# Moving the block line-up of a banded convolution from GpSimd to ScalarE, with more of the band spreading on VectorE

## The chip, the cores and the metric

The kernel runs on all 8 cores of one Trainium2 chip. Each core takes one prompt sequence (2048 tokens) and 16 of the 128 sample sequences (64 tokens). The metric is the device time of the slowest core in microseconds (us). Three runs of the kernel before gave 1510.84, 1512.85 and 1514.83 us, a median of 1512.85 us.

## The reference

One layer of a hybrid decoder: a convolution branch and a Mamba-2 branch share one input projection, and their gated sum goes through an output projection. What matters here is the convolution branch (1024 channels, 31 taps):

```python
u = conv_val * jax.nn.sigmoid(conv_glu)
u, new_conf_buf = causal_dwconv(u, conf_buf, conf_dw_w, conf_dw_b)
u = jax.nn.silu(layernorm(u, conf_ln_g, conf_ln_b)) * jax.nn.silu(conv_gate)
```

`causal_dwconv` is a depthwise convolution over time: every channel has its own 31 taps.

## The kernel before, in words

Each engine runs its own program in order, and semaphores tie them together. A list `ORDER` (lines 337 to 349), written out by hand, sets the sequence of pieces in the convolution part. TensorE, ScalarE and VectorE walk through the same list, each doing its share of a piece. GpSimd has a loop of its own (lines 1587 to 1593), and SyncE issues most transfers.

**Where u comes from.** A piece "vg" n (17 per half of the channels) is 16 matmuls of 512 columns on TensorE (line 502), a sigmoid on ScalarE (line 873) and a product on VectorE (line 1190, before it line 1187 or 1189 for the tail rows). SyncE writes the product to DRAM and reads it back in another order into `U4` (line 1811), 128 partitions (4 channels of a group by 32 time steps) by 82 time blocks by 128 channel groups.

**The convolution as banded matrices.** Channels are taken 4 at a time (a "group"; 128 groups in each half). Time is cut into 82 blocks of 32 steps. The convolution of a group is then two 128x128 matrices times 82 columns: one acts on the block itself and one on the block before it (lines 550 and 551). Each matrix holds four 32x32 bands on its diagonal. Eight groups make a piece "tp" z, and z runs from 0 to 31 (0 to 15 the first half of the channels, 16 to 31 the second). A piece tp z needs:

- the **spread** of its bands: the compact bands `Tc` (loaded by GpSimd's queue, line 1552, two buffers of four pieces each) are copied into the diagonal blocks of `Tx[z % 3]`. There are four copies of 32 partitions by 512 elements, two by VectorE (line 1200) and two by ScalarE (line 883);
- the **line-up** of its blocks: `U4[:, :, a:a + 8]` is copied into `U5[z % 2]` so that the 82 columns of a group are contiguous. GpSimd does this (line 1567): 128 partitions by 656 elements, each read 128 elements (256 bytes) after the last. It waits for tp z - 2 to be through with the buffer;
- then 16 matmuls of 82 columns each (lines 550, 551) into one of three PSUM banks, six groups to a bank;
- and `conv_out` (line 1213) on VectorE, which adds the bias and empties a bank into `Y4`. A bank can be filled again when the conv_out three banks earlier is done.

At a piece "tp" n VectorE and ScalarE first spread piece n + 2, and VectorE then empties the banks that piece n has filled.

**Two stretches interleave these pieces.** The first goes vg, tp, tp, vg, tp, tp and so on (vg 19 to 26 with tp 0 to 15). The second goes tp 16 to 31 with "gt" pieces between. A gt piece is 8 matmuls for the gate (line 570) and a silu on ScalarE (line 889). Between the stretches stand vg 27 to 33 and gt 0 to 5. After tp 31 VectorE takes 82 moments of the second half (line 1219) and TensorE sums them (line 578) for the layer norm. "ct" pieces are transposes of other data (line 532) with a copy on ScalarE (line 946).

```python
for j in range(8):
    ORDER += [("vg", 19 + j), ("tp", 2 * j), ("tp", 2 * j + 1)] + ([("ct", j)] if j < 2 else [])
ORDER += [("vg", 27 + j) for j in range(7)] + [("gt", j) for j in range(6)]
for j in range(16):
    ORDER += [("tp", 16 + j)] + [("gt", 6 + i) for i in range(9 * j // 16, 9 * (j + 1) // 16)]
```

Of the kernel before, what the change touches and what calls it, by code (L numbers as in the profile page):

```python
# [8 lines left out]
AF = mybir.ActivationFunctionType  # L9
# [63 lines left out]
def wid(k):  # L73
    return 512 if k < NB else 64
# [6 lines left out]
def build_pass(known):  # L81
# [9 lines left out]
    def ring(name, n):  # L91
        return [tally("%s%d" % (name, i), 16) for i in range(n)]
# [41 lines left out]
    def sb(name, shape, dtype, place):  # L134
        n = 1
        for d_ in shape[1:]:
            n *= d_
        off = (place[0] + 31) // 32 * 32
        place[0] = off + n * (4 if dtype == F32 else 2)
        assert place[0] <= 229344, (name, place[0])  # L140
        return nc.alloc_sbuf_tensor_at(name, list(shape), dtype, offset=off)[:]
# [80 lines left out]
    U4 = sb("U4", [128, 82, 128], BF16, [v0])  # L222
# [3 lines left out]
    U5 = [sb("U5%d" % i, [128, 8, 83], BF16, [RB0 + 12288 + 1344 * i]) for i in range(2)]  # L226
# [75 lines left out]
    pe_done, act_done, dve_done, pool_done = tally("pe_done"), tally("act_done"), tally("dve_done"), tally("pool_done")  # L302
# [3 lines left out]
    ud_out, u4_in, cs_in, up_out = ring("ud_out", 4), ring("u4_in", 3), tally("cs_in", 16), ring("up_out", 2)  # L306
# [128 lines left out]
    with nc.Block() as block:  # L435

        @block.tensor
        def _(e):
# [96 lines left out]

            def toep(z):
                h, a = divmod(8 * z, 128)
                e.wait_ge(*pool_done["ul", z])
                e.wait_ge(*dve_done["ex", z])
                e.wait_ge(*act_done["ex", z])  # L540
                for j in range(8):
                    G = a + j
                    n = 22 * h + G // 6
                    if G % 6 == 0:
                        if n >= 3:
                            e.wait_ge(*dve_done["tv", n - 3])
                        else:
                            e.wait_ge(*dve_done["dendd"])
                    out = ps[4 + n % 3][:, 82 * (G % 6):82 * (G % 6) + 82]
                    e.matmul(out, lhsT=Tx[z % 3][:, j, 0, :], rhs=U5[z % 2][:, j, 1:83], start=True, stop=False)  # L550
                    ins = e.matmul(out, lhsT=Tx[z % 3][:, j, 1, :], rhs=U5[z % 2][:, j, 0:82], start=False, stop=True)
                    if n in ends(z) and (G % 6 == 5 or G == 127):
                        ins.then_inc(*pe_done.up("tb", n))
                        if j == 7:
                            pe_done.also("tp", z)
                    elif j == 7:
                        ins.then_inc(*pe_done.up("tp", z))
# [292 lines left out]
        def _(e):  # L850
# [17 lines left out]
            def glu(n):  # L868
                np_ = rows(tile(n)[1])[1]
                e.wait_ge(*pe_done["vg", n])  # L870
                if n >= 2:
                    e.wait_ge(*dve_done["u", n - 2])
                e.activation(out=sgl[n % 2][0:np_, :], in_=ps[2 * (n % 2) + 1][0:np_, :], func=AF.Sigmoid).then_inc(*act_done.up("sgl", n))

            def spread(z):

                e.wait_ge(*tc_in[z // 4 % 2][z // 4])
                e.wait_ge(*pool_done["zero"])
                if z >= 3:
                    e.wait_ge(*pe_done["tp", z - 3])  # L880
                for c in (2, 3):
                    r = slice(32 * c, 32 * c + 32)
                    ins = e.activation(out=Tx[z % 3][r, :, :, r], in_=Tc[z // 4 % 2][r, 8 * (z % 4):8 * (z % 4) + 8], func=AF.Copy)
                ins.then_inc(*act_done.up("ex", z))

            def gate(m):
                c, k = divmod(m, 5)
                e.wait_ge(*pe_done["gt", m])
                e.activation(out=v[:, GO[c], blk(k)], in_=ps[m % 4][:, 0:wid(k)], func=AF.Silu).then_inc(*act_done.up("gt", m))
# [39 lines left out]
            for kind, n in ORDER:  # L929
                if kind == "vg":  # L930
                    glu(n)
                elif kind == "ada":
                    if n in (9, 15):
                        row(4 + n // 12)
                elif kind == "cq":
                    e.wait_ge(*pe_done["cq"])
                    e.activation(out=ecv, in_=v3(ps[5], 16), func=AF.Exp)
                    e.activation(out=cdv, in_=v3(ps[7], 16), func=AF.Exp)
                    e.activation(out=e_s, in_=ps[6][0:64, 32:64], func=AF.Exp).then_inc(*act_done.up("ec"))
                    e.wait_ge(*dve_done["dendd"])  # L940
                    e.activation(out=dendv, in_=dendv, func=AF.Exp).then_inc(*act_done.up("dend"))
                    e.activation(out=dend_s, in_=dend_s, func=AF.Exp).then_inc(*act_done.up("dend_s"))
                elif kind == "ct":
                    e.wait_ge(*pe_done["ct", n])
                    w = (1024, 512)[n]
                    e.activation(out=cst.rearrange("p a b q -> p (a b q)")[:, 1024 * n:1024 * n + w], in_=psb(7)[:, 0:w], func=AF.Copy).then_inc(
                        *act_done.up("cst", n))
                elif kind == "tp":
                    if n + 2 < 32:
                        spread(n + 2)  # L950
                elif kind == "gt":
                    gate(n)
                elif kind == "stat":
                    e.wait_ge(*dve_done["var"])
                    e.activation(out=mst[:, 1, :], in_=mst[:, 2, :], func=AF.Ln, bias=epsb).then_inc(*act_done.up("lnv"))
                    e.wait_ge(*act_done["lnv"])
                    e.activation(out=mst[:, 1, :], in_=mst[:, 1, :], func=AF.Exp, scale=-0.5).then_inc(*act_done.up("rstdv"))
                elif kind == "ln":
                    ln(n)
# [175 lines left out]
        def _(e):  # L1135
# [56 lines left out]
            def spread(z):  # L1192

                e.wait_ge(*tc_in[z // 4 % 2][z // 4])
                e.wait_ge(*pool_done["zero"])
                if z >= 3:
                    e.wait_ge(*pe_done["tp", z - 3])
                for c in (0, 1):
                    r = slice(32 * c, 32 * c + 32)
                    ins = e.tensor_copy(out=Tx[z % 3][r, :, :, r], in_=Tc[z // 4 % 2][r, 8 * (z % 4):8 * (z % 4) + 8])  # L1200
                ins.then_inc(*dve_done.up("ex", z))
# [319 lines left out]
        def _(e):  # L1521
# [26 lines left out]
            def fetch_t(i):  # L1548
                if i >= 2:
                    e.wait_ge(*dve_done["ex", 4 * (i - 2) + 3])  # L1550
                    e.wait_ge(*act_done["ex", 4 * (i - 2) + 3])
                e.dma_start(out=Tc[i % 2].rearrange("p a b c -> p (a b c)"), in_=w_tc[i]).then_inc(*tc_in[i % 2].up(i))

            def fetch_g(c):
                if c >= 4:
                    e.wait_ge(*pe_done["gt", 5 * (c - 4) + 4])
                e.dma_start(out=wgt[c % 4], in_=w_gt[GO[c]]).then_inc(*gt_in[c % 4].up(GO[c]))

            def line_up(z):

                if z % 16 == 0:
                    for t in u4_in:
                        e.wait_ge(*t[z // 16])
                if z >= 2:
                    e.wait_ge(*pe_done["tp", z - 2])
                a = 8 * (z % 16)
                e.tensor_copy(out=U5[z % 2][:, :, 1:83], in_=U4[:, :, a:a + 8].rearrange("p b g -> p g b")).then_inc(*pool_done.up("ul", z))  # L1567

            for k in range(4):
                rms(k, 128)  # L1570
            for j in range(2):
# [1 line left out]
            for h in range(2):  # L1573
                e.dma_start(out=ud[h, :, :, 64:82, :].rearrange("c t b g -> (c t) (b g)"),
                            in_=st_cs[h].rearrange("c t b g -> (c t) (b g)")).then_inc(*cs_in.up(h))
# [8 lines left out]
            ins.then_inc(*pool_done.up("zero"))  # L1584
            for c in range(4):
                fetch_g(c)
            for z in range(32):
                line_up(z)
                if z % 4 == 3 and z < 24:
                    fetch_t(z // 4 + 2)  # L1590
                if z == 17:
                    fetch_g(4)
                if z == 25:
                    fetch_g(5)
            e.wait_ge(*dve_done["ex", 31])
            e.wait_ge(*act_done["ex", 31])
            e.wait_ge(*pe_done["tp", 31])
# [119 lines left out]
            for n in range(-1, 33):  # L1717
                for s in range(8):
                    if 0 <= n < 32:
                        if s % 2 == 0:  # L1720
                            decayed(n, s // 2)
                        if n % 4 == 3 and s == 0:
                            g = n // 4
# [54 lines left out]
        def _(e):  # L1778
# [28 lines left out]
            def read_u(h, part):  # L1807
                a, b = ((0, 48), (48, 64), (64, 82))[part]
                if h:
                    e.wait_ge(*pool_done["ul", 15])  # L1810
                e.dma_start(out=U4[:, a:b, :], in_=ud[h, :, :, a:b, :].rearrange("c t b g -> (c t) b g")).then_inc(*u4_in[part].up(h))

            def written(*ns):
# [79 lines left out]
            for n in range(0, 33):  # L1893
                g, b = divmod(n, 4)
# [180 lines left out]
```

## Time and profile before

| | |
|---|---|
| median of the runs | 1512.85 us |
| the profiled execution, its own time | 1511.81 us |
| its span on the slowest core (core 6) | 1509.7 us |
| spans of the eight cores | 1497.0 to 1509.7 us |
| busy: TensorE, VectorE, ScalarE, GpSimd | 89%, 51%, 50%, 38% |

The profiled execution has its own time (1511.81) and, inside it, the span from first to last instruction of the slowest core (1509.7). Busy shares are of that span. A view by windows gives busy microseconds of each engine in a stretch. "Idle before" is how long the engine stood still ahead of an instruction and what ended it.

### The profile page before, as it was taken

What the parts mean: (1) busy time and instruction counts of PE and PEld (TensorE: products, weight loads), DVE (VectorE), ACT (ScalarE), POOL (GpSimd) and SP (SyncE); (2) the same over time, 40 slices, a digit from 0 to 9 for tenths busy, and PEclk for the clock granted to TensorE, in tenths of its full rate; (3) what the DMA queues carried; (4) which work ended last, traced back from release to release, by engine and by line L of the source; (5) the groups of instructions that cost most, each with busy time, mean ns of one, the idle gap of its engine ahead of it and who ended that gap; (6) DMA issues with size and microseconds to landing.
All of it is one profiled execution on the core that took longest, in us unless ns stands there. A gap on an engine that the chain in (4) does not pass through costs nothing.

```text
span 1509.7 us, 29156 instructions; the slowest of 8 cores (1497.0 to 1509.7 us)
## 1 busy us (share of the span) xinstructions
PE 1348.7 (89%) x8604; PEld 666.9 (44%) x8604; DVE 775.6 (51%) x1511; ACT 750.8 (50%) x1476; POOL 571.9 (38%) x605
## 2 busy tenths in 40 slices
PE   5486889885889999999999999999998999999997
PEld 2243444543544444444444444444443444444443
DVE  1251586867225756667575676857666112111133
ACT  1242552645646667667676767767665111111143
POOL 1010340500045555465564556556463001222255
PEclk9798999897899999999999999999999999999999
DMA  9929646232321524526153262513324823223146
GB/s 281 252 30 138 132 74 157 45 57 42 112 49 30 126 62 96 125 52 159 28 119 90 71 149 52 140 42 91 93 58 102 259 43 98 43 52 68 22 160 245
DMA packets 125519, 152.64 MB, mean 101 GB/s; under 512 B 29374, under 2 KB 105406, under 8 KB 121242
## 3 DMA queue, kind: packets, MB, share of 16 engines
q1 hardware_dynamic: 112410, 104.70, 23.1%
q0 software_dynamic: 12960, 46.08, 18.7%
q8 instruction: 78, 1.28, 0.4%
q14 instruction: 71, 0.58, 0.1%
HBM read 155.76 MB, written 43.95 MB: 132 GB/s over the span
## 4 chain that ended last, share of the span: by engine, by line
PE 68%; DVE 7%; DMA 6%; issue 6%; POOL 6%; ACT 5%; SPq 1%; DVEq 0%; ACTq 0%; POOLq 0%
PE ps L649 17%; PE ps L786 11%; PE ps L789 7%; PE ps L645 5%; PE ps L502 5%; PE ps L844 4%; PE ps L570 3%; DMA xt<-xp 3%; DMA ud<-ust 2%; PE ps L682 2%; POOL Dg L1615 1%; PE ps L752 1%; PE ps L457 1%; POOL yg L1745 1%; DVE bst L1219 1%
## 5 line engine op out<-in xcount | busy, mean ns | idle before, releaser
L649 PE MATMUL ps<-hT,rb 128*128 128x512 bf16 x1536 | 365.6, 381 | 26.1 <-ACT xact L978 15.9
L649 PEld LDWEIGHTS ps<-hT,rb 128*128 128x128 bf16 x1536 | 136.4, 98 | 215.1 <-issue 78.4
L1060 ACT ACTIVATE sgc<-ps 128x512 f32<-128x512 f32 (+1 forms) x80 | 40.8, 522 | 234.3 <-PE ps L789 231.3
L502 PE MATMUL ps<-wv,hT 128*128 128x512 bf16 (+1 forms) x544 | 126.3, 393 | 13.5 <-DVE ust L1190 13.5
L645 PE MATMUL ps<-xpad,Dg 128*128 128x512 bf16 x512 | 122.7, 382 | 6.1 <-POOL xpad L1623 4.5
L1634 POOL TENSOR_TENSOR Hd<-HT,dt_all 128x256 f32<-128x256 f32 x128 | 87.8, 686 | 100.9 <-DVE HT L1359 100.6
L1740 POOL TENSOR_TENSOR xdtd<-xdt,dt_all 128x1024 bf16<-128x1024 bf16 x32 | 60.9, 1902 | 169.9 <-DVE xdt L1484 169.9
L1355 DVE TENSOR_TENSOR ytmp<-ps,dt_all 128x256 f32<-128x256 f32 x128 | 54.0, 422 | 134.0 <-PE ps L699 132.4
L786 PE MATMUL ps<-yn,rc 128*128 128x512 bf16 x512 | 115.7, 379 | 0.0
L1347 DVE SCALAR_TENSOR_TENSOR MT<-ps,cbm 128x512 bf16<-128x512 f32 x128 | 87.7, 686 | 53.1 <-ACT ps L988 46.4
L973 ACT ACTIVATE xpad<-ps 128x512 bf16<-128x512 f32 x128 | 76.3, 596 | 62.0 <-PE ps L649 50.0
L1454 DVE TENSOR_TENSOR sgc<-ps,sgc 128x512 f32<-128x512 f32 (+1 forms) x40 | 23.2, 597 | 147.0 <-ACT sgc L1060 147.0
L978 ACT ACTIVATE xact<-ps,KF 128x512 bf16<-128x512 f32 x128 | 83.6, 687 | 18.0 <-PE ps L645 8.8
L1760 POOL TENSOR_TENSOR merged<-merged,sgc 128x512 bf16<-128x512 bf16 (+1 forms) x40 | 40.0, 1010 | 130.2 <-DVE sgc L1454 130.2
L502 PEld LDWEIGHTS ps<-wv,hT 128*128 128x128 bf16 (+1 forms) x544 | 54.2, 101 | 79.5 <-issue 23.3
L1745 POOL TENSOR_TENSOR yg<-yg,zs 128x1024 f32<-128x1024 f32 x32 | 68.0, 2125 | 31.3 <-DVE yg L1372 31.3
L988 ACT ACTIVATE ps<-ps 128x512 f32<-128x512 f32 x128 | 74.0, 579 | 11.4 <-PE ps L682 10.7
L983 ACT ACTIVATE zs<-ps 128x512 bf16<-128x512 f32 x64 | 38.2, 597 | 80.7 <-PE ps L649 78.8
L786 PEld LDWEIGHTS ps<-yn,rc 128*128 128x128 bf16 x512 | 49.7, 98 | 58.5
L1567 POOL COPY U<-U 128x656 bf16<-128x656 bf16 x32 | 43.3, 1377 | 78.3 <-PE ps L570 36.1
L645 PEld LDWEIGHTS ps<-xpad,Dg 128*128 128x128 bf16 x512 | 45.0, 97 | 62.9 <-issue 17.8
L1065 ACT ACT_TABLE_LOAD x55 | 70.6, 1283 | 1.0
(259 smaller groups left out, 2587.8 us busy)
## 6 DMA issues: line engine op xcount, KB each, us to landing
h0f<-st_h SPq DMA_DIRECT2D x64, 256.0 KB, 4.5
o_hs<-h0f SPq DMA_DIRECT2D x64, 256.0 KB, 2.8
wa<-w_ada SPq DMA_DIRECT2D x12, 1024.0 KB, 15.8
rb<-w_wg POOLq DMA_DIRECT2D x8, 1536.0 KB, 11.4
xt<-xp SPq DMA_DIRECT2D x16, 512.0 KB, 20.5
h0T<-st_hT POOLq DMA_DIRECT2D x32, 256.0 KB, 4.7
ynd<-ynst SPq DMA_DIRECT2D x32, 256.0 KB, 2.2
yn<-ynd SPq DMA_DIRECT2D x4, 2048.0 KB, 21.3
```

The costliest lines, as they stand in the source:

```text
L502: ins = e.matmul(ps[2 * (n % 2) + j][0:np_, :], lhsT=hT[:, kc, a:a + np_], rhs=w[:, j, kc, :], start=(kc == 0), stop=(kc == 7))
L645: ins = e.matmul(bank, lhsT=Dg[:, j, tap, :], rhs=xpad[u % 2][:, j, tap:tap + 512], start=(tap == 0), stop=(tap == 3))
L649: ins = e.matmul(bank, lhsT=w[:, kc, c0_:c0_ + 128], rhs=hT[:, kc, blk(s)], start=(kc == 0), stop=(kc == 7))
L786: e.matmul(bank, lhsT=w[:, cc, :], rhs=rhs, start=(cc == 0), stop=(cc == nk - 1))
L789: ins = e.matmul(bank, lhsT=w[:, nk + kc, :], rhs=hT[:, kc, blk(k)], start=(kc == 0), stop=(kc == 7))
L973: e.activation(out=xpad[u % 2][:, j, 3:515], in_=bank, func=AF.Copy).then_inc(*act_done.up("ev", "p", u, j))
L978: e.activation(out=xact[u % 2][:, j, :], in_=bank, func=AF.Silu, bias=prm[:, col:col + 1]).then_inc(*act_done.up("ev", "c", u, j))
L988: e.activation(out=ps[5 + c % 2], in_=ps[5 + c % 2], func=AF.Exp).then_inc(*act_done.up("E", n))
L1065: e.activation(out=wrm[:, j:j + 1], in_=epsb, func=AF.Exp if j else AF.Silu).then_inc(*act_done.up("wrm", n, j))
L1347: e.scalar_tensor_tensor(out=MT[c % 2], in0=v3(ps[5 + c % 2], 4), scalar=1.0, in1=cbm[:, c:c + 1, :].broadcast_to([128, 4, 128]), op0=ALU. ...
L1634: e.tensor_tensor(out=hq(Hd), in0=hq(HT[u // 4 % 2]), in1=bch(cdv, u, c, 64), op=ALU.mult).then_inc(*pool_done.up("Hd", n))
L1745: e.tensor_tensor(out=yg[(n - 1) % 2], in0=yg[(n - 1) % 2], in1=zs[(n - 1) % 2], op=ALU.mult).then_inc(*pool_done.up("yg", n - 1))
```

## The change

ScalarE does the line-up in place of GpSimd, with the same access patterns. At a piece tp n it lines up piece n + 2, right after its part of the spread. Pieces 0 and 1 are lined up after the sigmoid of vg 19, pieces 16 and 17 ahead of the silu of gt 5. VectorE spreads three of the four partition groups and ScalarE one. GpSimd keeps only its transfers, which now follow each other with their own waits. TensorE and SyncE wait for ScalarE's line-up.

```diff
             def toep(z):
                 h, a = divmod(8 * z, 128)
-                e.wait_ge(*pool_done["ul", z])
+                e.wait_ge(*act_done["ul", z])
...
-                for c in (2, 3):
+                for c in (3,):
                     r = slice(32 * c, 32 * c + 32)
                     ins = e.activation(out=Tx[z % 3][r, :, :, r], in_=Tc[z // 4 % 2][r, 8 * (z % 4):8 * (z % 4) + 8], func=AF.Copy)
                 ins.then_inc(*act_done.up("ex", z))
+
+            def line_up(z):
+                if z % 16 == 0:
+                    for t in u4_in:
+                        e.wait_ge(*t[z // 16])
+                if z >= 2:
+                    e.wait_ge(*pe_done["tp", z - 2])
+                a = 8 * (z % 16)
+                e.activation(out=U5[z % 2][:, :, 1:83], in_=U4[:, :, a:a + 8].rearrange("p b g -> p g b"), func=AF.Copy).then_inc(
+                    *act_done.up("ul", z))
...
                 if kind == "vg":
                     glu(n)
+                    if n == 19:
+                        line_up(0)
+                        line_up(1)
...
                 elif kind == "tp":
                     if n + 2 < 32:
                         spread(n + 2)
+                    if n < 14 or 16 <= n < 30:
+                        line_up(n + 2)
                 elif kind == "gt":
+                    if n == 5:
+                        line_up(16)
+                        line_up(17)
                     gate(n)
...
-                for c in (0, 1):
+                for c in (0, 1, 2):
                     r = slice(32 * c, 32 * c + 32)
                     ins = e.tensor_copy(out=Tx[z % 3][r, :, :, r], in_=Tc[z // 4 % 2][r, 8 * (z % 4):8 * (z % 4) + 8])
...
-            for z in range(32):
-                line_up(z)
-                if z % 4 == 3 and z < 24:
-                    fetch_t(z // 4 + 2)
-                if z == 17:
-                    fetch_g(4)
-                if z == 25:
-                    fetch_g(5)
+            for i in range(2, 6):
+                fetch_t(i)
+            fetch_g(4)
+            fetch_t(6)
+            fetch_t(7)
+            fetch_g(5)
...
             def read_u(h, part):
                 a, b = ((0, 48), (48, 64), (64, 82))[part]
                 if h:
-                    e.wait_ge(*pool_done["ul", 15])
+                    e.wait_ge(*act_done["ul", 15])
```

## Rows read from the trace of the kernel before

**Rows 1.** Pieces of the chain of waits, second stretch and after: start, us, what.
```profile
267.09 1.73 PE ps L570 x8
273.17 2.90 PE ps L570 x8
302.21 15.96 DVE bst L1219 x82
```

**Rows 2.** Busy by windows: PE, PEld, DVE, ACT, POOL, clock, DMA share, GB/s.
```profile
184.00:227.00 43.00, 35.83 (x341) 20.52 (x339) 33.84 (x58) 23.92 (x38) 18.12 (x16) 0.96 0.45 74
266.00:302.00 36.00, 28.91 (x329) 17.96 (x327) 31.84 (x48) 22.72 (x38) 20.25 (x18) 0.86 0.29 46
```

**Rows 3.** What TensorE waited for, 175 to 320: us in total, times, longest.
```profile
PE ps L550 <- DVE Y L1213: 13.3, 12, 2.3
```

**Rows 4.** Groups by line and form, 170 to 320: busy us, mean ns.
```profile
L1567 POOL COPY U<-U 128x656 bf16<-128x656 bf16 x32 | 43.3, 1377 | 78.3 <-PE ps L570 36.1 <-PE ps L551 28.6 <-DMA U<-ud 13.6
L1200 DVE COPY Tx<-Tc 32x512 bf16<-32x512 bf16 x64 | 39.5, 618 | 0.5
L883 ACT ACTIVATE Tx<-Tc 32x512 bf16<-32x512 bf16 x62 | 38.8, 626 | 1.1
L1213 DVE TENSOR_TENSOR Y<-ps,KA 128x492 f32<-128x492 f32 x42 | 27.1, 668 | 14.3 <-PE ps L551 13.5
```

**Rows 5.** VectorE's timeline, second stretch: start, us, line.
```profile
275.40 0.57 DVE L1200 COPY Tx<-Tc 32x512 bf16<-32x512 bf16 x2
277.31 2.75 DVE L1200 COPY Tx<-Tc 32x512 bf16<-32x512 bf16 x2
```

**Rows 6.** GpSimd's timeline, the same time.
```profile
277.27 2.65 POOL L1567 COPY U<-U 128x656 bf16<-128x656 bf16 x2 [2.63 <-PE ps L551]
```

**Rows 7.** Windows of line 1200 alone: VectorE busy (count), clock, DMA.
```profile
184.00:227.00 43.00, 17.51 (x31) 0.96 0.45 74
266.00:302.00 36.00, 19.26 (x26) 0.86 0.29 46
```

**Rows 8.** Short windows around changes of TensorE's clock, columns as rows 2.
```profile
203.00:210.00 7.00, 4.87 (x50) 2.82 (x48) 6.46 (x12) 4.15 (x7) 3.04 (x3) 1.00 0.61 105
268.00:273.00 5.00, 2.18 (x36) 1.60 (x35) 4.91 (x7) 4.23 (x7) 3.10 (x3) 1.00 0.61 68
273.00:278.00 5.00, 5.00 (x46) 2.94 (x44) 4.19 (x8) 1.79 (x3) 2.07 (x2) 0.66 0.43 80
```

**Rows 9.** ScalarE's groups by form, whole span: copies of 512 and 1024 elements.
```profile
L946 ACT ACTIVATE cst<-ps 128x1024 bf16<-128x1024 bf16 x1 | 1.0, 1025 | 0.0
L946 ACT ACTIVATE cst<-ps 128x512 bf16<-128x512 bf16 x1 | 0.6, 597 | 0.6 <-PE ps L532 0.6
```

**Rows 10.** TensorE's timeline, first stretch: a pair without waits, two of five waits.
```profile
195.91 0.20 PE L550 MATMUL ps<-U,Tx 128*128 128x82 bf16 x1
...
197.12 3.62 PE L502 MATMUL ps<-wv,hT 128*128 128x512 bf16 x16
...
201.64 0.20 PE L550 MATMUL ps<-U,Tx 128*128 128x82 bf16 x1 [0.45 <-DVE Y L1213]
...
209.60 0.20 PE L550 MATMUL ps<-U,Tx 128*128 128x82 bf16 x1 [2.08 <-DVE Y L1213]
```

**Rows 11.** DMA issue of Tc by GpSimd at 280.7: KB, us to landing.
```profile
Tc<-w_tc POOLq DMA_DIRECT2D x1, 512.0 KB, 6.9
```

**Rows 12.** Timeline of all engines at the start of the first stretch.
```profile
179.83 0.20 PE L550 MATMUL ps<-U,Tx 128*128 128x82 bf16 x1
180.13 1.28 ACT L873 ACT_TABLE_LOAD   x1 [1.78 <-PE ps L502]
181.42 0.60 ACT L873 ACTIVATE sgl<-ps 128x512 f32<-128x512 f32 x1
183.00 0.61 PE L532 MATMUL ps<-KB,cpt 128*128 128x128 bf16 x8 [1.13 <-DVE cpt L1307]
183.44 3.62 PE L502 MATMUL ps<-wv,hT 128*128 128x512 bf16 x16
```

More of the change, by code:

```diff
@@ L1557, in fetch_g @@
                 e.dma_start(out=wgt[c % 4], in_=w_gt[GO[c]]).then_inc(*gt_in[c % 4].up(GO[c]))
[L1559 to L1567, printed above, removed]
             for k in range(4):
```

## The prediction

> **What bounds the kernel now.** I read the chain of waits first. TensorE carries 68% of it, so a change on other engines pays only where TensorE waits for them. Of what the diff touches, the chain passes the tp pieces. Where tp 31 ends, it goes over VectorE's 82 moments, 16 us long, with nothing between [rows 1]. So a microsecond won before tp 31 moves all that follows. Then I read what TensorE waited for between 175 and 320 us: 13.3 us in 12 waits on VectorE's emptying of PSUM banks (line 1213) [rows 3]. Busy time by windows says who is behind: from 266 to 302 us VectorE is busy 31.8 of 36.0 us, TensorE 28.9 at a mean clock of 0.86, ScalarE 22.7 and GpSimd 20.3 [rows 2]. VectorE sets the pace there, and less clearly from 184 to 227.
>
> VectorE's own lines say why. Its two spread copies take 0.57 us together in one place and 2.75 in another [rows 5]. The slow pair lies exactly beside two line-ups of GpSimd [rows 6], and the other slow ones do so too. Over both stretches a copy costs 618 ns on average [rows 4], where 283 ns is the quiet price (half of 0.57). So GpSimd's line-up bounds the kernel though GpSimd is idle half the time: it holds up VectorE.
>
> There is a second loss. TensorE is busy only 2.2 of 5 us from 268 to 273, and the next 5 us run at a granted clock of 0.66, with stretches at 1.2 GHz; after 203 to 210, with 4.9 of 7 us busy, no fall followed [rows 8]. A gate piece takes 2.90 us there in place of 1.73 [rows 1]. There are three such falls in the second stretch. With the tp pieces beside it I put one at 1.7 us.
>
> **Removed.** All 32 line-ups of GpSimd, 43.3 us [rows 4]. On GpSimd itself this is worth nothing, being beside other work. Its value is VectorE's: 26 spread copies from 266 to 302 take 19.3 us [rows 7]. Three quiet copies for each of the 13 pieces are 39 x 0.283 = 11.0 us. VectorE then needs 31.8 - 19.3 + 11.0 = 23.6 us in the second stretch, against 31.8.
>
> **Added to ScalarE.** A spread copy goes (626 ns [rows 4]), a line-up comes. No row shows ScalarE reading SBUF at a stride of 256 bytes. Low end: its copies of 512 and 1024 elements take 597 and 1025 ns, 0.836 ns for an element [rows 9]. From the 626 ns of its own SBUF copy, 144 more elements give 0.75 us. High end: GpSimd's 1.38 us for the very pattern [rows 4]. I take 0.75, since the nearest row is the same engine, type and memory, and keep 1.38 for the range. In the second stretch (spreads 18 to 31, 14 pieces) ScalarE needs 22.7 - 14 x 0.63 + 14 x 0.75 = 24.4 us.
>
> The Trainium skill has a rule that speaks against this choice (SBUF — State Buffer, the note on cachelines): consecutive accesses run at full bandwidth only within a 16-byte line and pay a penalty on each new one, and here every element opens a new line. No run shows it for ScalarE; it is the second rival below.
>
> **The second stretch, summed.** TensorE needs 16 pieces of 0.6 us (a pair takes 1.21 [rows 10]), 7 full gates of 1.73 and two small ones, some 22.2 us. ScalarE needs 24.4, VectorE 23.6. All three lean on each other, but the order holds up: in a period of two tp pieces and a gate, ScalarE has 0.6 + 2 x (0.63 + 0.75), with gaps 3.4 us, and TensorE 2.9. ScalarE becomes the bound. With 0.9 us for TensorE's last piece and the last bank, and 0.8 for starting behind the two line-ups ahead of gt 5, the stretch takes 26.1 us where it took 36.0: -9.9. TensorE would be 85% busy, more than from 203 to 210, after which no fall came [rows 8], so I expect none of the three falls of the clock; their 5 us are part of the 9.9, since ScalarE alone paces now.
>
> **New waits.** A line-up waits for tp z - 2 in ScalarE's queue. Behind it stand the next sigmoid or silu, and for these VectorE's product waits. In the first stretch a period is 3.45 + 1.2 us on TensorE and 3.4 on ScalarE, so 1.2 us of cover is left; at 1.38 us a line-up it would be gone. The bands' transfer takes 6.9 us [rows 11], and its two buffers leave four pieces, 6.8 us at the new pace: late by a few tenths at pieces 24 and 28. For this and for the coupling I add 1.0 us.
>
> **The first stretch.** Its start gets worse. Line-ups 0 and 1 were ready before TensorE asked (piece 0 ran from 179.8), and what held the next vg was the transposes behind the split of line 1307, at 183.0 [rows 12]. Now ScalarE must first end the sigmoid of vg 19 (182.0), so piece 0 starts at 182.9 and piece 1 at 183.65; with 0.6 for it and 0.6 for the transposes, the vg follows at 184.85 in place of 183.44: +1.4. The split itself loses its slow neighbour, but is no longer last. Later, of five waits for VectorE, the two short ones (like 201.64) go, and with them the same delay once more in the pair: 2 x 0.8 = -1.6. The three long ones (like 209.60) stay: they follow the chain vg, sigmoid, product, spread, bank, in which the spread changes from 0.98 to 0.85 us twice and from 0.57 to 0.85 once, together +0.0. Net -0.2. TensorE idles 2.9 us at 180, so a fall of its clock may come there: half of 1.7, +0.8.
>
> **Edits at nothing.** GpSimd's fetches of bands and gate weights are no longer queued behind line-ups and wait only for their buffers. The next weights leave the queue some 10 us earlier, and nothing reads them before 420. SyncE's read of the second half waits for ScalarE's line-up 15 instead, long before the data is written. ScalarE and VectorE's earlier spreads 0 and 1 lie beside TensorE's vg 17 and 18.
>
> **Sum.** -9.9 + 1.0 - 0.2 + 0.8 = -8.3 us. The profiled execution had 1511.8 us (span 1509.7 and 2.1 around it), so 1503.5; the median of the runs is 1.0 higher, so 1504.5.
>
> **Rivals.** *First, the clock keeps falling* although ScalarE paces: two or three falls stay. A period at 1.2 GHz costs TensorE 5.1 us against 3.4. That gives back 3 x 1.7: 1509.6. For it: TensorE still waits in each period. Against it: [rows 8]. *Second, the stride doubles ScalarE's element time.* A line-up is then 0.75 + 0.55 = 1.3 us. The second stretch has 16 on the path and the start of the first two more: 18 x 0.55 = +9.9, so 1514.4, no change. Every 0.1 us of a line-up costs 1.8 us, and the gain is gone at 1.21. The Trainium skill's note on cachelines (SBUF — State Buffer) would lead here. For it: GpSimd needs 2.1 ns for an element of this copy. *Third, slower:* ScalarE's line-up costs what GpSimd's does, 1.38 us, and its queue is the new bound. ScalarE then needs 33 us in the second stretch, TensorE idles a third of it, and the clock falls as before, now with ScalarE's silus late too. 18 x 0.63 = 11.3 and 1.7 for a fall: 1517.5. It decides from 1.45 us a line-up without a fall, from 1.36 with one. *Fourth, VectorE's copies stay slow with GpSimd quiet:* 39 x 0.62 = 24.2 us for 19.3 makes the second stretch 5 us longer, 1519. Rows 5 and 6 speak against it.
>
> **How the numbers follow.** Forecast 0.52; clock rival 0.09; doubled element 0.27; the third 0.09; the fourth 0.03. The forecast's own range is 1500.5 to 1508.5 (falls of the clock, the coupling, 0.1 us of a line-up either way). The range of 8 in 10 reaches over the doubled element: 1500.5 to 1515.5. A measurement tells 0.3%, 4.5 us, from no change. Faster takes the forecast and a part of the clock rival, 0.55. Same has the rest of that and the doubled element, 0.34. Slower has the last two, 0.11.
>
> **What the changed profile would show.** Line 1200 at about 283 ns for each of 96 copies. ScalarE's line-up near 0.75 us (this is the number that decides). The moments starting near 292 us instead of 302. TensorE's waits for line 1213 between 266 and 292 all but gone, a clock near 1.00 there, and ScalarE busy over nine tenths. The vg after the first transposes at about 184.9. The prediction is wrong if the line-up exceeds 1 us, if copies beside a quiet GpSimd stay above 400 ns, or if gates of 2.9 us are still seen.

## The result

The changed kernel takes 1515.52 us (median of 12 runs) against 1512.42 us for the kernel before in the same session. One of the 12 ran at 1553 us, with four cores at a lower granted clock, and such slow runs are left out of every ratio; the other 11 lie between 1512.54 and 1518.93. The ratio is 1.0023, with a 95% interval of 1.0013 to 1.0032: by the ratio 3.5 us slower. On the 1512.85 us of the prediction that is 1516.3 us, where 1504.5 was forecast with a range up to 1515.5.

The profiled execution took 1514.65 us. Its slowest core is core 0, where that of before was core 6. First the groups by line and form from 170 to 320 us, as in [rows 4], with TensorE's line 550, and last that line in the kernel before:

```profile
L893 ACT ACTIVATE U<-U 128x656 bf16<-128x656 bf16 x32 | 42.4, 1332 | 1.5 <-PE ps L532 0.5 <-PE ps L551 0.3
L1218 DVE COPY Tx<-Tc 32x512 bf16<-32x512 bf16 x96 | 26.9, 280 | 2.4 <-DMA Tc<-w_tc 1.5
L883 ACT ACTIVATE Tx<-Tc 32x512 bf16<-32x512 bf16 x30 | 18.7, 625 | 0.7
L550 PE MATMUL ps<-U,Tx 128*128 128x82 bf16 x256 | 23.9, 204 | 19.6 <-ACT U L893 7.8 <-DVE Y L1231 7.6 <-DVE Tx L1218 3.7
L550 PE MATMUL ps<-U,Tx 128*128 128x82 bf16 x256 | 24.4, 204 | 14.8 <-DVE Y L1213 13.3 <-ACT v L889 0.7 <-DVE cpt L1305 0.5
```

VectorE's 96 copies take 280 ns each, the quiet price; before, 64 copies took 618. The line-up takes 1332 ns on ScalarE, not 750. TensorE waits 19.6 us ahead of line 550 where it waited 14.8, of which 13.3 for VectorE's emptying [rows 3]. The line-up now releases 7.8 us of it and the emptying 7.6; the 3.7 us put down to line 1218 belong to the line-up as well, as shown below.

The windows of [rows 2], now of core 0, columns as there:

```profile
184.00:227.00 43.00, 37.19 (x349) 21.89 (x349) 26.70 (x67) 34.08 (x38) 1.66 (x4) 0.92 0.44 72
266.00:302.00 36.00, 26.84 (x326) 16.54 (x325) 22.96 (x59) 34.49 (x41) 2.18 (x4) 0.95 0.48 69
```

In the second stretch VectorE fell from 31.8 to 23.0 us (23.6 was forecast) and ScalarE rose from 22.7 to 34.5 of 36. The bound has changed engines. One period of ScalarE's timeline shows it:

```profile
278.58 0.57 ACT L899 ACTIVATE v<-ps 128x512 bf16<-128x512 f32 x1
279.18 0.62 ACT L883 ACTIVATE Tx<-Tc 32x512 bf16<-32x512 bf16 x1
279.83 1.33 ACT L893 ACTIVATE U<-U 128x656 bf16<-128x656 bf16 x1
281.19 0.62 ACT L883 ACTIVATE Tx<-Tc 32x512 bf16<-32x512 bf16 x1
281.84 1.33 ACT L893 ACTIVATE U<-U 128x656 bf16<-128x656 bf16 x1
283.06 0.59 ACT L899 ACTIVATE v<-ps 128x512 bf16<-128x512 f32 x1
```

From silu to silu it is 4.5 us without a gap, where 3.4 was forecast. Of what the prediction named, four things came: the 280 ns, VectorE's 23 us, ScalarE busy over nine tenths, and few waits for the emptying of banks in the second stretch (1.2 us from 266 to 304 us, before 6.4). The size of the line-up, which was to decide, did not come, nor did the clock near 1.00, the moments at 292 us and the vg at 184.9. The chain of waits crosses to the moments at 303.6 us:

```profile
279.80 1.73 PE ps L570 x8
287.25 2.47 PE ps L570 x8
303.56 15.96 DVE bst L1237 x82
```

A gate piece of 2.47 us is there again: on this core one fall of the clock stands where core 6 of the kernel before had three. The window around it, columns as [rows 8]:

```profile
284.00:289.00 5.00, 3.53 (x38) 2.28 (x35) 4.08 (x11) 4.88 (x7) 0.54 (x1) 0.66 0.70 131
```

The three falls were those of the slowest core alone. In windows of 2 us from 264 us to the moments, five of the other seven cores of the kernel before had one fall and two had none. In the changed kernel five cores have one and three have none.

The start of the first stretch, ScalarE's timeline and then TensorE's:

```profile
182.90 0.60 ACT L873 ACTIVATE sgl<-ps 128x512 f32<-128x512 f32 x1
183.39 2.52 ACT L893 ACTIVATE U<-U 128x656 bf16<-128x656 bf16 x2
```

```profile
185.16 0.20 PE L550 MATMUL ps<-U,Tx 128*128 128x82 bf16 x1 [3.70 <-DVE Tx L1218]
...
187.36 1.06 PE L532 MATMUL ps<-KB,cpt 128*128 128x128 bf16 x8
188.21 4.32 PE L502 MATMUL ps<-wv,hT 128*128 128x512 bf16 x16
```

TensorE stands 3.7 us before piece 0. The row names VectorE's copy as releaser, but a wait for several semaphores is put down to whichever looks last; of the three things piece 0 waits for, the first line-up is the one that ran in that gap. Then the transposes take 1.06 us for 0.61 and the vg 4.32 for 3.62 [rows 12]: part of them ran at 1.2 GHz (the granted clock is 0.81 on average from 184 to 193 us).

Since the slowest core is another one in each profile, I also took the stages from the timelines of all eight cores. The table gives medians over the cores in us: from the sigmoid of vg 19 to that of vg 20, on to vg 27, and from the first silu of gt to the moments.

| kernel | vg 19 to 20 | vg 20 to 27 | first silu to moments | ratio of the time |
|---|---|---|---|---|
| before | 4.5 | 42.4 | 40.5 | 1 |
| changed | 9.8 | 43.3 | 41.6 | 1.0023 |
| line-up without the stride (ScalarE) | 8.6 | 43.3 | 34.9 | 0.9950 |
| four groups on VectorE | 10.1 | 43.9 | 38.0 | 1.0031 |
| line-up moved alone | 10.2 | 46.8 | 49.8 | 1.0123 |
| spread moved alone | 4.5 | 47.3 | 46.9 | 1.0066 |
| line-up on VectorE | 9.9 | 39.1 | 39.8 | 1.0005 |
| first two on GpSimd | 5.4 | 41.1 | 41.4 | 0.9992 |
| that, and four groups on VectorE | 4.2 | 45.6 | 37.6 | 0.9993 |
| first two on GpSimd, banks emptied first | 5.4 | 37.8 | 41.9 | 0.9965 |
| that, and four groups on VectorE | 4.1 | 39.2 | 37.6 | 0.9968 |
| before, banks emptied first | 4.3 | 38.6 | 42.6 | 0.9970 |
| before, line-up without the stride | 4.1 | 42.4 | 34.4 | 0.9941 |

In the row of before, core 6 is an exception: its last stage took 43.4 us, against 39.8 to 41.1 on the other seven. Each row of stages is one execution. The time after the moments, in code that no edit here touches, is 1203.8 to 1209.2 us in the median core of these kernels, so a few microseconds between two rows can be chance.

The stage from vg 20 to vg 27 is a mix of two kinds of cores, and the clock tells them apart. In the kernel before, the four cores without a fall in it took 41.5 to 41.7 us, three with one fall 43.1 to 43.3, and one with two falls 45.0. In the changed kernel two cores without a fall took 40.0, and six with two falls 43.2 to 43.4. A fall costs 1.6 or 1.7 us here. The first fall of core 0 and the same window of core 3, which has none:

```profile
196.00:200.00 4.00, 4.00 (x18) 1.57 (x15) 1.63 (x5) 1.81 (x2) 0.00 (x0) 0.57 0.11 18
196.00:200.00 4.00, 1.82 (x23) 1.13 (x21) 3.64 (x10) 3.40 (x5) 0.00 (x0) 1.00 0.24 42
```

### The profile page after: what moved, and what is told of

It is laid out like the page before. It is cut to its first block, busy times and chain, and to the rows that moved or that the text cites. A ratio compares the mean times of both kernels' runs of the same rounds, so it can differ in the third digit from the quotient of the medians.

```text
span 1513.1 us, 29156 instructions; the slowest of 8 cores (1499.6 to 1513.1 us)
## 1 busy us (share of the span) xinstructions
PE 1350.7 (89%) x8604; PEld 667.9 (44%) x8604; DVE 760.4 (50%) x1543; ACT 772.0 (51%) x1476; POOL 528.0 (35%) x573
## 4 chain that ended last, share of the span: by engine, by line
PE 68%; DMA 6%; ACT 6%; DVE 6%; issue 6%; POOL 5%; SPq 2%; DVEq 0%; ACTq 0%; POOLq 0%
PE ps L649 18%; PE ps L786 11%; PE ps L789 7%; PE ps L645 5%; PE ps L502 5%; PE ps L844 4%; DMA xt<-xp 3%; PE ps L570 2%; DMA ud<-ust 2%; PE ps L682 2%; POOL Dg L1621 1%; PE ps L752 1%; PE ps L457 1%; DMA rb<-w_c 1%; DVE bst L1237 1%
## 5 line engine op out<-in xcount | busy, mean ns | idle before, releaser
L502 PE MATMUL ps<-wv,hT 128*128 128x512 bf16 (+1 forms) x544 | 129.1, 399 | 14.8 <-DVE ust L1208 14.8
L1751 POOL TENSOR_TENSOR yg<-yg,zs 128x1024 f32<-128x1024 f32 x32 | 68.0, 2124 | 31.8 <-DVE yg L1390 31.8
L786 PE MATMUL ps<-v,rb 128*128 128x512 bf16 (+1 forms) x320 | 66.9, 354 | 3.2 <-DMA rb<-w_c 2.6
```

What stands on the lines that cost most here:

```text
L502: ins = e.matmul(ps[2 * (n % 2) + j][0:np_, :], lhsT=hT[:, kc, a:a + np_], rhs=w[:, j, kc, :], start=(kc == 0), stop=(kc == 7))
L786: e.matmul(bank, lhsT=w[:, cc, :], rhs=rhs, start=(cc == 0), stop=(cc == nk - 1))
L1751: e.tensor_tensor(out=yg[(n - 1) % 2], in0=yg[(n - 1) % 2], in1=zs[(n - 1) % 2], op=ALU.mult).then_inc(*pool_done.up("yg", n - 1))
```

## The experiments

The theory, A: the stride doubles ScalarE's time for an element, and this alone ate a gain that is otherwise real. The rivals: the gain was never there, or another part of the change costs.

**Run 1, the stride taken away.** The same number of elements is read as neighbours, so wrong channels and blocks are convolved.

```diff
-                e.activation(out=U5[z % 2][:, :, 1:83], in_=U4[:, :, a:a + 8].rearrange("p b g -> p g b"), func=AF.Copy).then_inc(
+                e.activation(out=U5[z % 2][:, :, 1:83], in_=U4.rearrange("p b g -> p (b g)")[:, 656 * (z % 16):656 * (z % 16) + 656].rearrange("p (g b) -> p g b", g=8), func=AF.Copy).then_inc(
```

> The changed kernel with one edit: ScalarE's line-up reads 656 neighbouring elements in place of elements 256 bytes apart (the kernel then convolves wrongly placed data; the amount of work is the same). Theory A, the stride doubled ScalarE's element time and that ate the gain: a line-up falls from 1.33 to about 0.75 us, and with 18 of them on the path the time falls by 0.58 x 18 = 10 us against the changed kernel, to a ratio of 0.995 to the kernel before. Rival B, quieting GpSimd is worth much less than the 8 us I summed, since TensorE, not VectorE, bounds most cores: the line-up is 0.75 us all the same, but the ratio stays between 0.998 and 1.000. Rival C, the price is one of ScalarE's write side or of a fight over SBUF: the line-up stays above 1.1 us and the time at 1.002.

The ratio is 0.9950 (0.9933 to 0.9968). The group by line, 170 to 320 us:

```profile
L893 ACT ACTIVATE U<-U 128x656 bf16<-128x656 bf16 x32 | 23.8, 749 | 4.9 <-DMA U<-ud 2.2 <-PE ps L532 1.1 <-PE ps L551 0.9
```

The line-up costs 749 ns, the 0.75 us of the forecast, and the time is what was forecast for it: 1512.85 x 0.995 = 1505.3 us against 1504.5. The two ratios differ by 0.0073, 11 us, for 0.58 us a line-up; 1.8 us for each 0.1 us would be 10.5. Rivals B and C fall: the price is the stride's, and the gain is there. That the sizes agree so well is partly chance. The stages of the table give 7.9 of the 11 us (1.2 at the start, the price of two line-ups, and 6.7 in the last); the other 3 lie ahead of the sigmoid of vg 19 (182.4 against 179.1 us in the median core), where both kernels do the same work. Nor does the stride alone eat the gain: without it the start still takes 8.6 us where the kernel before takes 4.5.

**Run 2, all four groups spread by VectorE.**

```diff
-            spread(0)
-            spread(1)
...
-                    if n + 2 < 32:
-                        spread(n + 2)
...
-                for c in (0, 1, 2):
+                for c in (0, 1, 2, 3):
```

> The changed kernel, but VectorE spreads all four groups and ScalarE none. Theory A (ScalarE's queue of sigmoid or silu, 2 spreads and 2 line-ups, 4.5 us in a period, is the bound in the second stretch): ScalarE's period falls to 3.3 us and VectorE's rises to 3.9, so the second stretch gets shorter by 0.5 us for each of 7 periods, some 3 us, ratio about 1.000. Rival B: TensorE or the chain vg, sigmoid, product, spread, bank is the bound; one copy more in it (0.28 us) costs as much as it saves, ratio 1.002 or above.

The last stage got 3.6 us shorter, as theory A has it. The ratio is 1.0031 (1.0019 to 1.0044) all the same, no better than the changed kernel, and that is rival B's number. The piece that A explains is there; in the whole time it is not seen, and the two intervals overlap. The two earlier stages took 0.9 us of it back. The rest is open; the tail after the moments was 1206.4 us in the median core, as in the changed kernel (1206.1), but 1212.5 on the slowest core.

**Run 3, the line-up moved alone.**

```diff
-                for c in (3,):
+                for c in (2, 3):
...
-                for c in (0, 1, 2):
+                for c in (0, 1):
```

> The line-up alone moves to ScalarE; the spreads stay two and two as in the kernel before. Theory A: ScalarE then needs 0.6 + 4 x 0.63 + 2 x 1.33 = 5.8 us in a period against 4.5 in the changed kernel, 1.3 us more for each of 7 periods of the second stretch and, beyond TensorE's 4.65, some 1.1 us for each of 8 periods of the first: 16 to 18 us slower than the changed kernel, ratio 1.013. Rival B (ScalarE is not the bound): within 5 us of the changed kernel, ratio 1.003 to 1.006.

The ratio is 1.0123 (1.0107 to 1.0139), A's number. The windows, columns as [rows 2]:

```profile
184.00:227.00 43.00, 36.24 (x338) 21.32 (x339) 20.39 (x47) 38.01 (x48) 1.61 (x3) 0.89 0.40 66
266.00:302.00 36.00, 26.13 (x257) 15.22 (x255) 14.37 (x36) 33.04 (x44) 2.15 (x4) 0.86 0.61 107
```

ScalarE is busy 33.0 of 36 us and VectorE only 14.4, and the kernel is the slowest of all. An engine freed beyond need gives nothing once another is full.

**Run 4, the spread moved alone** (the kernel before with the loops of the changed kernel: three groups on VectorE, one on ScalarE).

```diff
-                for c in (2, 3):
+                for c in (3,):
...
-                for c in (0, 1):
+                for c in (0, 1, 2):
```

> The kernel before with the other part alone: GpSimd lines up, VectorE spreads three groups and ScalarE one. Theory A (a VectorE copy waits out GpSimd's line-ups): line 1200 stays near 0.6 us a copy or somewhat less, VectorE's sum in the second stretch rises by 4 to 8 us, and the kernel is 4 to 8 us slower, ratio 1.003 to 1.005. Rival B (the slowing comes once for each pair of copies, not for each copy, so a third copy costs its quiet 0.28 us): ratio within 0.002 of 1, since ScalarE has room.

The ratio is 1.0066 (1.0050 to 1.0081), beyond the upper end of A. Beside GpSimd's line-up 96 copies cost 514 ns each:

```profile
L1200 DVE COPY Tx<-Tc 32x512 bf16<-32x512 bf16 x96 | 49.3, 514 | 0.9
L1567 POOL COPY U<-U 128x656 bf16<-128x656 bf16 x32 | 42.6, 1354 | 84.0 <-DMA U<-ud 54.6 <-PE ps L551 29.5
```

Against the 39.5 us of [rows 4] it is 9.8 us more for 32 copies, 306 ns for each: the third copy mostly costs its quiet price. The single copies show why. On the eight cores of the kernel before, 206 of the 512 copies took over 400 ns, and every one of them ended 0.14 to 0.16 us after a line-up of GpSimd had ended (as in [rows 5] and [rows 6]: 280.06 after 279.92). Copies that met no line-up took 282 ns in the median. In run 4 it is 205 of 768, with the same distance. So a copy that meets a line-up waits for its end, and the third copy of a piece hardly ever meets one more. That is the rival's mechanism, though not its conclusion: 16 copies of 0.306 us are 4.9 us for each stretch, and the stages grew by 4.9 and 6.4. VectorE had no room for them even at that price. So each part alone makes the kernel slower, and only together are they nearly neutral.

**Run 5, the price by stride.** For piece z the line-up reads at a stride of (1, 2, 4, 8, 16, 128, 6, 12)[z % 8] elements of 2 bytes.

```diff
+                a, st = 8 * (z % 16), (1, 2, 4, 8, 16, 128, 6, 12)[z % 8]
+                flat = U4.rearrange("p b g -> p (b g)")
+                src = U4[:, :, a:a + 8].rearrange("p b g -> p g b") if st == 128 else flat[:, 0:656 * st:st].rearrange("p (g b) -> p g b", g=8)
```

> The changed kernel, in which ScalarE's line-up reads its 656 elements at a stride of 1, 2, 4, 8, 16, 128, 6 and 12 elements (2 bytes each) for pieces z % 8 = 0 to 7; apart from the pieces at 128 it copies wrongly placed data. Theory A (a step, as the 16-byte line has it): about 0.75 us up to 6 elements (12 bytes) and 1.33 us from 8 elements (16 bytes) on, the same at 16 and at 128. Rival (the price grows with the share of elements that open a new line): 0.75 at 1, then rising over 2, 4 and 6 to 1.33 at 8. Rival (only very long strides cost): 0.75 up to 16.

ScalarE's timeline, pieces 2 to 10 in order, so strides of 4, 8, 16, 128, 6, 12, 1, 2 and 4 elements:

```profile
184.46 0.80 ACT L895 ACTIVATE U<-U 128x656 bf16<-128x656 bf16 x1 [0.53 <-PE ps L551]
185.93 1.38 ACT L895 ACTIVATE U<-U 128x656 bf16<-128x656 bf16 x1
191.19 1.38 ACT L895 ACTIVATE U<-U 128x656 bf16<-128x656 bf16 x1
193.82 1.31 ACT L895 ACTIVATE U<-U 128x656 bf16<-128x656 bf16 x1 [0.60 <-PE ps L551]
200.07 1.10 ACT L895 ACTIVATE U<-U 128x656 bf16<-128x656 bf16 x1
201.85 1.39 ACT L895 ACTIVATE U<-U 128x656 bf16<-128x656 bf16 x1
204.74 0.75 ACT L895 ACTIVATE U<-U 128x656 bf16<-128x656 bf16 x1
206.16 0.75 ACT L895 ACTIVATE U<-U 128x656 bf16<-128x656 bf16 x1
209.40 0.79 ACT L895 ACTIVATE U<-U 128x656 bf16<-128x656 bf16 x1
```

Up to 8 bytes the stride is free or nearly so (0.75 to 0.80 us). At 12 bytes it costs 1.10, and from 16 bytes on 1.31 to 1.40 over all pieces, at 256 bytes no more than at 16. The truth lies between the two first theories: not a single step, and flat on both sides of 12 bytes. The Trainium skill (SBUF — State Buffer, the note on cachelines) gives a line of 16 bytes and at least two hits in it for full bandwidth. By that, 8 bytes are free and 16 are not, and these rows agree: with two elements in each line the copy takes 0.8 us, with one 1.38. The same note puts the stride that costs nothing for bf16 at 8 elements; here 8 elements (16 bytes) take 1.38 us, and the measurement decides.

**Run 6, the line-up on VectorE** (it spreads one group, ScalarE three).

> The changed kernel with the line-up on VectorE; it spreads one group and ScalarE three. It measures VectorE's price for the same strided read. If VectorE doubles its element time as ScalarE does, the copy takes about 1.4 us, and with 1.6 us of emptying and 0.57 of spreads a period of the second stretch costs VectorE 5 us: as slow as the changed kernel or slower, ratio 1.003 to 1.006. If VectorE reads at one element a cycle whatever the stride, it takes 0.75 us and a period costs it 3.7, ScalarE 4.4: the second stretch as long as in the changed kernel, the start 1 us shorter, ratio 1.001.

```diff
-                for c in (0, 1, 2):
+                for c in (0,):
...
+                    if n < 14 or 16 <= n < 30:
+                        line_up(n + 2)
```

The ratio is 1.0005 (0.9991 to 1.0019). VectorE's group and TensorE's:

```profile
L1210 DVE COPY U<-U 128x656 bf16<-128x656 bf16 x32 | 28.3, 890 | 7.7 <-DMA U<-ud 7.7
L550 PE MATMUL ps<-U,Tx 128*128 128x82 bf16 x256 | 24.0, 205 | 17.0 <-ACT Tx L883 10.9 <-DVE Y L1223 4.4 <-ACT sgl L873 0.9
```

VectorE does the same strided copy in 0.89 us, two thirds of ScalarE's price and nearer to the 0.75 than to the 1.4 us that I had named. The start did not get 1 us shorter (9.9), while the stage from vg 20 to vg 27 fell to 39.1, which I had not expected. TensorE now waits for ScalarE's spreads. Of the three engines VectorE is the cheapest for this copy, but it has the least room.

**Run 7, pieces 0 and 1 lined up by GpSimd; run 8, that with four groups on VectorE.**

```diff
-                    if n == 19:
-                        line_up(0)
-                        line_up(1)
...
+            line_up(0)
+            line_up(1)
             for i in range(2, 6):
                 fetch_t(i)
```

> The changed kernel, but GpSimd lines up pieces 0 and 1, as in the kernel before. Theory: the start of the first stretch (sigmoid of vg 19 to that of vg 20) takes 9.8 us in the changed kernel and 4.5 in the kernel before, because line-ups 0 and 1 stand behind that sigmoid; it falls back to about 5, and the ratio goes from 1.0023 to 0.999. Rival: the start is bound by something else as well (the transposes of ct, the clock); less than 2 us come back, ratio 1.001 to 1.002.

> Both at once: GpSimd lines up pieces 0 and 1, VectorE spreads all four groups. If the two add (second stretch 3.6 us shorter as in the run with four groups on VectorE, start 5 us shorter), the ratio is 0.996 to 0.998. If the shorter second stretch is lost again as in that run alone, 0.999 to 1.000.

Run 7 gives 0.9992 (0.9976 to 1.0008): the first stage falls from 9.8 to 5.4 us, as expected. Run 8 gives 0.9993 (0.9977 to 1.0010), short of the 0.996 to 0.998 of two gains that add. The last stage is 4 us shorter and the time is not. Here the table says where it went: the stage from vg 20 to vg 27 takes 45.6 us for 41.1. Part of it is the clock. The core without a fall took 42.4, one with a single fall 44.2, and the six others 45.6 to 46.1. In run 7 four cores without a fall took 40.3 or 40.4. So with the fourth copy the stage is about 2 us longer without any fall, and the falls are the rest; that the copy brings them on is not shown.

**Runs 9 to 11, VectorE empties banks before it spreads.** Run 9 is run 7 with this edit, run 10 is run 8 with it, run 11 the kernel before with nothing but this edit.

```diff
-                    if n + 2 < 32:
-                        spread(n + 2)
                     for b in ends(n):
                         conv_out(b)
+                    if n + 2 < 32:
+                        spread(n + 2)
```

> The changed kernel with GpSimd lining up pieces 0 and 1, and VectorE emptying the banks of piece n before it spreads piece n + 2 in place of after. Theory: TensorE's long waits for line 1213 (about 2.2 us, three in the first stretch) have 0.87 us of spread in them, which goes: 2.6 us in the first stretch and 1 to 2 in the second. From 0.999 (the run with GpSimd's first two) to 0.996 to 0.997. Rival: VectorE's spreads are then late themselves, since they stand behind the wait for the bank's end; no gain, 0.999 or above.

> The same with all four groups spread by VectorE. The second stretch was 3.6 us shorter with four groups (38.0 against 41.6 us from the first silu to the moments). With the order turned it should be near 36, and the kernel at 0.994 to 0.996, if nothing in the first stretch takes it back; 0.997 to 0.999 if VectorE's 1.13 us of spreads are late there.

> The kernel before (GpSimd lines up, spreads two and two) with only VectorE's order turned. Theory: the gain of the order belongs to VectorE's chain and not to ScalarE's line-up, so it comes here too: three waits shorter by 0.98 us and some of the second stretch, 0.997. Rival: copies slowed by GpSimd stand behind the emptying now and hold up the pieces instead, 1.000.

The ratios are 0.9965 (0.9952 to 0.9977), 0.9968 (0.9943 to 0.9993) and 0.9970 (0.9945 to 0.9995). The gain is in the first stretch: 41.1 to 37.8 us in run 9, 42.4 to 38.6 in run 11. There the long waits stand [rows 10], and they get shorter. What TensorE waited for from 186 to 230 us, on core 6 of the kernel before and on core 6 of run 11:

```profile
PE ps L550 <- DVE Y L1213: 6.9, 5, 2.3
PE ps L550 <- DVE Y L1213: 3.2, 3, 1.3
```

The other cores have 6.8 or 6.9 and 3.1 to 3.4. Between cores without a fall of the clock the gain is 2.5 us in run 9 (40.3 to 37.8; 2.6 was expected) and 3.0 in run 11 (41.6 to 38.6; three times 0.98 was expected). The rest is falls that did not come: in run 11 no core has one in this stage. The second stretch gains nothing (41.4 to 41.9, 40.5 to 42.6), so that half of the theory fell. Run 10 fell short too: its last stage took 37.6 us, not 36, and the ratio is above the 0.994 to 0.996 expected and no better than that of run 9. TensorE's group in run 9:

```profile
L550 PE MATMUL ps<-U,Tx 128*128 128x82 bf16 x256 | 23.5, 202 | 14.7 <-ACT U L893 7.0 <-DVE Y L1228 6.8 <-ACT sgl L873 0.3
```

Run 9 beats both kernels (1507.63 us where the kernel before took 1513.52). But run 11 is as good within the intervals without moving the line-up at all.

**Run 12, the kernel before with GpSimd's stride taken away** (the edit of run 1 in GpSimd's copy, so wrong channels and blocks again).

> The kernel before, in which GpSimd's line-up reads 656 neighbouring elements (wrongly placed data, the same amount). If GpSimd's copy doubles its element time for the stride as ScalarE's does, it falls from 1.38 to about 0.75 us, VectorE's copies lose half of their slowing (from 618 to some 450 ns) and the kernel gains about 4 us, 0.997. If GpSimd's price does not depend on the stride, nothing moves: 1.38 us, 1.000.

The ratio is 0.9941 (0.9920 to 0.9963), more than expected. Groups by line, 170 to 320 us:

```profile
L1200 DVE COPY Tx<-Tc 32x512 bf16<-32x512 bf16 x64 | 23.6, 369 | 4.1 <-DMA Tc<-w_tc 3.7
L1567 POOL COPY U<-U 128x656 bf16<-128x656 bf16 x32 | 23.6, 759 | 86.8 <-PE ps L570 39.0 <-PE ps L551 32.4 <-DMA U<-ud 15.2
```

GpSimd's copy falls from 1377 to 759 ns and VectorE's copies from 618 to 369. I had expected half of their slowing to go; three quarters went. Only 108 of the 512 copies on the eight cores are still over 400 ns, in place of 206, and they average 0.75 us in place of 1.14: a line-up half as long is met half as often, and it holds the copy up little more than half as long. The Trainium skill (GPSIMD Engine Reference, Performance pitfalls for Q7 kernels) puts a read at a stride of more than 8 bytes at 1.5 times the price of a close one. The measured ratio for this copy is 1.8, and the measurement decides.

## Why the prediction was wrong

- **What bounds the kernel: right.** VectorE, slowed by GpSimd's line-up. Its copies fell from 618 to 280 ns, and its second stretch to 23.0 us. Run 12 shows it without moving anything.
- **"I take 0.75, since the nearest row is the same engine, type and memory": this is the step that failed.** The row lacked what mattered, the stride. The line-up took 1.33 us. With 18 on the path, 18 x 0.58 = 10.4 us, the forecast becomes 1514.9; measured, on the same base, 1516.3. Run 1 shows the cause from the other side: without the stride the line-up took 0.749 us and the kernel 0.9950, 1505.3 us. The second rival (a line-up of 1.3 us, 1514.4) was this case, at 0.27. The Trainium skill's note on cachelines (SBUF — State Buffer) spoke for the second rival, and I gave the like engine more weight than the like access.
- **The start: mis-sized.** The first line-ups cost +1.4 in the sum, 2.6 with the true price, and the fall of the clock, which I had counted half (0.8), came: vg 20 took 4.32 us. Together that is some 4.2 us. The stage grew by 5.3 in the median core, and by 4.0 from the 5.8 us of core 6, on which I had built. Run 7 takes back 4.4. The fall is not the change's alone: in the kernel before, cores 0 and 3 had one in this place and took 10.9 and 10.5 us.
- **The second stretch: its base was one core's.** I set 36.0 us against 26.1, from the slowest core with three falls of the clock. That core's stage took 43.4 us where the median core had 40.5, so the 5 us that I took back for the falls were not there on the other cores. Run 1 shortened the stage by 5.6 us in the median core, where my sum had 8.9 (the 9.9 less the 1.0 for coupling). That run 1 met the forecast in the total is partly luck: from ScalarE's first spread (168.4 us) to the moments the median core gained 5.0 us, and 2.1 more stood before it, ahead of anything that the change touches. The interval of the ratio, 5 to 10 us, holds both.
- **Later waits of the first stretch: right, and then lost.** I had -1.6 us from the two short ones. The five waits became two or three, and without a fall of the clock the stage from vg 20 to vg 27 went from 41.6 to 40.0 us. But six of the eight cores now have two falls each in it, 12 in all where the kernel before had 5, and the median grew by 0.9 (also in run 1). The sum had no term for these falls. The long waits stayed, as forecast.
- **The bands' transfer: right at this pace.** VectorE waits 1.5 us for it once (the group of line 1218), near the 1.0 allowed for it and the coupling. At the pace of the forecast it would have cost more: in run 1 ScalarE, the bound, waits 1.34 us for it on core 0 and 1.53 on core 3.
- **The third rival** wanted 1.38 us and a fall of the clock for 1517.5. The changed kernel had 1.33 and one fall, and ended between the second and the third. **The fourth** is excluded by the 280 ns. **The first** is partly so: falls stayed, on five of eight cores one each in the second stretch, but the base had no three to lose outside core 6.

## What to carry to other kernels

When a copy moves to another engine, its price goes by its access pattern first: find a row with the same stride, or count the bound that has it in the middle of the range. Without the stride (and so with wrong data) either kernel is 0.5 to 0.6% faster than the kernel before, while changing the engine gained nothing with or without it. Before an engine is relieved, look at the order of its work: emptying what the next engine waits for ahead of preparing what it needs later won 0.3% in either kernel, with a swap of two lines. A base for a sum should come from several cores, since one profiled core can hold falls of the clock that are its own. And before a stage that got longer is explained by waits, compare its cores with and without a fall: here that turned a loss of 0.9 us into a gain of 1.6 and two falls.

## What the runs showed of the hardware

- ScalarE's copy of 128x656 bf16 in SBUF: 0.75 us at strides of 2 and 4 bytes, 0.79 to 0.80 at 8, 1.10 at 12, 1.31 to 1.40 from 16 to 256. GpSimd: 0.76 with neighbouring elements, 1.38 at 256 bytes. VectorE: 0.89 at 256 bytes.
- VectorE's copies of 32x512 bf16 cost 280 ns with GpSimd quiet, 369 beside GpSimd's copies of 0.76 us, 514 (three to a piece) and 618 (two to a piece) beside those of 1.35 to 1.38 us. Each copy over 400 ns (206 of 512 in the kernel before) ended 0.14 to 0.16 us after a GpSimd copy had ended: it waits the long one out, so halving the long one gave back three quarters.
- A fall of TensorE's granted clock from 2.4 to 1.2 GHz cost 1.6 or 1.7 us in the stage from vg 20 to vg 27 (41.6, 43.2 and 45.0 us with none, one and two; 40.0 and 43.3 with none and two). Cores that run the same program differ in how many they have.
